# Key turns ahead of row blocks, output turns ahead of key turns, and samples' steps spread over the retention heads

**Profiler page.** The page is one execution under the profiler, slowest core; times in us unless marked ns, Lnnn a source line. Parts: engine busy times, 40 slices in busy tenths (PEclk is TensorE's granted clock), DMA queues, the critical chain, the costliest instruction groups (busy, mean ns, idle before and its releaser), DMA issues.

```text
span 2760.1 us, 57205 instructions; the slowest of 8 cores (2742.8 to 2760.1 us)
## 1 busy us (share of the span) xinstructions
PE 2480.8 (90%) x19930; PEld 1295.7 (47%) x19930; DVE 1218.7 (44%) x2265; ACT 1149.8 (42%) x2093; POOL 783.1 (28%) x872
## 2 busy tenths in 40 slices
PE   3888999999899999998989967999998999998898
PEld 0244455555555555555545534444443445554443
DVE  0245465544644555446544453223226534343323
ACT  0246445455454454554545533555122233332222
POOL 2023333223323342233322532332104212122123
PEclk8989999999999999999999988999999999999899
DMA  9764423433244333342342363774304130232334
GB/s 217 226 178 107 70 48 80 46 72 70 36 78 66 55 82 36 77 67 49 78 53 58 84 96 107 184 207 153 42 1 48 17 47 13 54 66 50 104 92 130
DMA packets 330310, 230.75 MB, mean 84 GB/s; under 512 B 188898, under 2 KB 294734, under 8 KB 327974
## 3 DMA queue, kind: packets, MB, share of 16 engines
q1 hardware_dynamic: 211140, 167.64, 21.4%
q0 software_dynamic: 118896, 59.45, 17.9%
HBM read 205.47 MB, written 64.48 MB: 98 GB/s over the span
## 4 chain that ended last, share of the span: by engine, by line
PE 69%; DVE 9%; issue 7%; ACT 5%; DMA 4%; SPq 3%; POOL 1%; DVEq 0%; another core or an unknown queue 0%; ACTq 0%; POOLq 0%
PE pair L766 19%; PE pair L1525 8%; PE pair L780 5%; PE pair L2560 4%; PE pair L1797 4%; DVE pair L1077 4%; PE pair L2211 3%; PE pair L1933 3%; PE pair L823 3%; PE pair L849 3%; PE pair L362 2%; PE pair L2204 2%; PE pair L2218 2%; DMA hT<-w_out_e 2%; SPq L283 2%
## 5 line engine op out<-in xcount | busy, mean ns | idle before, releaser
L1077 DVE SCALAR_TENSOR_TENSOR pair<-T,pair 128x512 f32<-128x512 bf16 x704 | 453.7, 691 | 457.2 <-PE pair L823 439.7
L977 ACT ACTIVATE pT<-pair 128x1024 bf16<-128x1024 f32 x352 | 360.2, 1023 | 527.8 <-DVE pair L1077 520.0
L766 PE MATMUL pair<-hT,w 128*128 128x512 bf16 x2048 | 495.6, 387 | 52.9 <-ACT V L957 41.8
L766 PEld LDWEIGHTS pair<-hT,w 128*128 128x128 bf16 x2048 | 184.2, 99 | 270.8 <-issue 79.4
L780 PE MATMUL pair<-w,hT 128*128 128x256 bf16 x2048 | 250.5, 277 | 8.3 <-DVE sf L1169 3.8
L766 PE MATMUL pair<-hT,wg 128*128 128x512 bf16 x1024 | 224.6, 379 | 0.0
L780 PEld LDWEIGHTS pair<-w,hT 128*128 128x128 bf16 x2048 | 193.6, 99 | 45.2 <-issue 14.3
L1525 PE MATMUL pair<-hT,yt 128*128 128x512 bf16 x896 | 196.7, 379 | 0.0
L823 PE MATMUL pair<-qT,kT 64*128 64x64 bf16 (+3 forms) x3456 | 149.6, 213 | 8.1 <-issue 7.6
L766 PEld LDWEIGHTS pair<-hT,wg 128*128 128x128 bf16 x1024 | 98.7, 98 | 119.9 <-issue 4.0
L1236 POOL TENSOR_SCALAR tconv<-U,PT,PT 128x512 f32<-128x512 f32 x64 | 50.2, 784 | 369.2 <-DVE U L1096 369.2
(11 more groups left out here) (292 smaller groups left out, 3700.7 us busy)
## 6 DMA issues: line engine op xcount, KB each, us to landing
xbuf<-xp POOLq DMA_DIRECT2D x32, 512.0 KB, 7.1
V<-VN SPq DMA_DIRECT2D x32, 512.0 KB, 5.8
xbuf<-xp SPq DMA_DIRECT2D x32, 512.0 KB, 5.1
yt<-Ysc SPq DMA_DIRECT2D x14, 1024.0 KB, 5.8
hT<-ada_w_e SPq DMA_DIRECT2D x48, 256.0 KB, 6.5
w<-w_in_e POOLq DMA_DIRECT2D x48, 256.0 KB, 7.7
hT<-ada_w_o SPq DMA_DIRECT2D x48, 256.0 KB, 5.6
VN<-V SPq DMA_DIRECT2D x16, 512.0 KB, 2.7
```

Source lines behind the costliest of these rows:

```text
L766: i = e.matmul(p[:, :], lhsT=W[:, k, c0:c0 + 128], rhs=hT[:, k, t0:t0 + 512], start=k == 0, stop=k == 7)
L977: e.activation(out=l.pT[J % 3].rearrange("p h n -> p (h n)"), in_=pair[J % 2][:, :], func=AF.Exp).then_inc(*l.exp.up(J))
L1077: i = e.scalar_tensor_tensor(out=v, in0=t, scalar=float(SLOPES[2 * g + hh] * DIL[kind[1]]), in1=v, op0=ALU.mult, op1=ALU.add)
```

**Old kernel.**

| | before |
|---|---|
| time, median of 3 | 2794.62 us (2764.19 to 2805.32) |
| the profiled execution's own time | 2761.59 us |
| its span | 2760.1 us |
| TensorE (PE) busy | 2480.8 us, 90% |
| VectorE (DVE) busy | 1218.7 us, 44% |
| ScalarE (ACT) busy | 1149.8 us, 42% |
| granted TensorE clock, mean | 0.965 of full speed |

**Computes.**

```python
# layer 0: h = rmsnorm(x) * (1 + scale) + shift; z = h @ w_in; conv and window attention; then
out = concat([y_a, y_b]) @ w_out;  x = x + gate * out
# layer 1, mixer D, per head, chunks of 128 tokens; a sample is one chunk of one token
def retention_chunk(state, q, k, v, log_g):
    scores = einsum('bihk,bjhk->bhij', q, k) * decay
    inner = einsum('bhij,bjhv->bihv', scores, v)
    cross = einsum('bihk,bhkv->bihv', q, state) * exp((t + 1) * log_g)
    new_state = exp(L * log_g) * state + einsum('bjhk,bjhv->bhkv', k * exp((L - 1 - t) * log_g), v)
    return new_state, inner + cross
o = o * rsqrt(mean(o * o, axis=-1) + EPS);  y_d = o * silu(gd)
```

**Change tried.** In the attention stage the slots of two units put the turn first, and in the last half head the `e` tiles start five slots later. In output projection 0 the turns of normed rows and their evictions come one tile later. In retention the output's turn stands ahead of the key turn on TensorE, and its copy ahead of the key copy on VectorE. The samples' segments are six instead of four, a segment's sum and its gating stand in steps of their own, head 2's stand in steps 1 to 6 of head 3, and head 3's own, its projection too, in steps 8 to 14; its last turn follows the first tile of output projection 1.

```diff
-    FULL = ["cg3", "xv3", "K0", "K1", "cg0", "xv0", "K2 T0", "bg0", "K3", "cg1", "xv1", "K4 T1", "bg1", "K5", "cg2", "xv2", "K6 T2",
-            "bg2", "K7", "q0", "bg3", "q1 T3", "q2", "q3"]
-    LAST = ["cg3", "xv3", "cg0", "xv0", "bg0", "cg1", "xv1", "bg1", "e0", "cg2", "e1", "xv2", "e2", "bg2", "e3", "bg3", "e4", "e5",
-            "e6", "e7", "", "", "", ""]
+    FULL = ["cg3", "xv3", "K0", "K1", "cg0", "xv0", "T0 K2", "bg0", "K3", "cg1", "xv1", "T1 K4", "bg1", "K5", "cg2", "xv2", "T2 K6",
+            "bg2", "K7", "q0", "bg3", "T3 q1", "q2", "q3"]
+    LAST = ["cg3", "xv3", "cg0", "xv0", "bg0", "cg1", "xv1", "bg1", "cg2", "xv2", "", "bg2", "bg3", "e0", "e1", "e2",
+            "e3", "e4", "e5", "e6", "e7", "", "", ""]
...
                     o0_tile_pe(e, ti, half, part)
-            if sub and t2:
-                turned(t2 - 1)
+            if not sub and t2 > 1:
+                turned(t2 - 2)
+        turned(NTI // 2 - 2)
...
-            if ti % 2 and ti >= 3:
-                evicted(ti // 2 - 1)
+            if ti % 2 == 0 and ti >= 4:
+                evicted(ti // 2 - 2)
             normed(ti)
+        evicted(NTI // 2 - 2)
         evicted(NTI // 2 - 1)
...
+    SEGS = ["states", "more", "out", "sum", "y", "turn"]
+
     def tail_at(hd, n):
-        if hd and n in (2, 5, 8, 11):
-            return (2, 5, 8, 11).index(n) + 1
+
+        if hd < 3 and n == 15:
+            return hd, "proj"
+        if hd in (1, 2) and n in (2, 5, 8, 9, 10, 11):
+            return hd - 1, SEGS[(2, 5, 8, 9, 10, 11).index(n)]
+        if hd == 3 and 1 <= n <= 6:
+            return 2, SEGS[n - 1]
+        if hd == 3 and n in (8, 10, 11, 12, 13, 14):
+            return 3, (["proj"] + SEGS)[(8, 10, 11, 12, 13, 14).index(n)]
         return None
...
-            if seg == 0:
+            if seg == "proj":
                 sample_proj_pe(e, "d", hd, WD[hd % 2], 1024, d.t_pe, lambda k: d.t_act.at(("z",) + k))
-            elif seg in (1, 2):
-                if seg == 1:
+            elif seg in ("states", "more"):
...
             if n == 14 and hd + 1 < 4:
                 seed(hd + 1)
+            if x >= 1:
+                turn_y(x - 1)
             if x + 1 < NX:
                 turn_keys(x + 1)
                 if n % 4 in (1, 2):
...
                 gates(x + 1)
                 scores(x + 1)
-            if x >= 1:
-                turn_y(x - 1)
-            seg = tail_at(hd, n)
-            if seg:
-                tail(hd - 1, seg)
-            if n == 15:
-                tail(hd, 0)
+            if tail_at(hd, n):
+                tail(*tail_at(hd, n))
         turn_y(NX - 1)
-        for seg in (1, 2, 3, 4):
-            tail(3, seg)
...
+            elif seg == "sum":
                 e.wait_ge(*d.t_dve.at(("ss", hd)))
                 rstd_act(e, d.sf[:, 0:1], 256, d.t_act, hd)
-            elif seg == 4:
+            elif seg == "turn":
...
                 e.tensor_reduce(out=d.sf[:, 0:1], in_=s_w1, axis=AX.X, op=ALU.add).then_inc(*d.t_dve.up(("ss", hd)))
+            elif seg == "y":
                 e.wait_ge(*d.t_act.at(("rstd", hd)))
                 e.wait_ge(*(d.t_pe.at(("y", hd - 1)) if hd else c.t_pe.at(("y", 3))))
                 e.scalar_tensor_tensor(out=s_y2, in0=d.o4, scalar=d.sf[:, 0:1], in1=sg2, op0=ALU.mult, op1=ALU.mult).then_inc(*d.t_dve.up(("y", hd)))
...
                 keys(x + 1)
+            if x >= 1:
+                turned_y(x - 1)
             if x + 1 < NX:
                 turned_keys(x + 1)
-            if x + 1 < NX:
                 mask(x + 1)
-            if x >= 1:
-                turned_y(x - 1)
             if n == 0 and hd:
                 final(hd - 1)
-            seg = tail_at(hd, n)
-            if seg:
-                tail(hd - 1, seg)
-            if n == 15:
-                tail(hd, 0)
+            if tail_at(hd, n):
+                tail(*tail_at(hd, n))
         gated(NX - 1)
         turned_y(NX - 1)
         final(3)
-        for seg in (1, 2, 3, 4):
-            tail(3, seg)
...
+            if ti == 0:
+                e.wait_ge(*d.t_dve.at(("y", 3)))
+                to_ysT_pe(e, "d", 3, s_y2, 2, d.t_pe, d.t_act.at(("y", 3)))
...
+        e.wait_ge(*d.pe.at(("g", 63)))
```

More of the change, by code:

```diff
@@ L2172, in tail @@
         def tail(hd, seg):
-            if seg == 0:
+            if seg == "proj":
                 sample_proj_pe(e, "d", hd, WD[hd % 2], 1024, d.t_pe, lambda k: d.t_act.at(("z",) + k))
-            elif seg in (1, 2):
-                if seg == 1:
+            elif seg in ("states", "more"):
+                if seg == "states":
                     e.wait_ge(*d.t_dve.at(("ksel", hd)))
-                for s in ((0, 1), (2, 3))[seg - 1]:
+                for s in (0, 1) if seg == "states" else (2, 3):
                     for kc in range(2):
@@ L2181, in tail @@
                         e.matmul(p[:, 0:256], lhsT=d.ksel[0:NS, s, kc * 128:(kc + 1) * 128], rhs=zs1[0:NS, 512:768], start=True, stop=True).then_inc(*d.t_pe.up(("ts", hd, s, kc)))
-                if seg == 2:
+                if seg == "more":
                     p = take(e, ("d", "tq", hd), d.t_dve.at(("qsel", hd)))
@@ L2186, in tail @@
                     i.then_inc(*d.t_pe.up(("tq", hd)))
-            elif seg == 3:
+            elif seg == "out":
                 p = take(e, ("d", "os", hd), d.t_act.at(("o4", hd)))
@@ L2193, in tail @@
                 i.then_inc(*d.t_pe.up(("os", hd)))
-            else:
+            elif seg == "turn":
                 e.wait_ge(*d.t_dve.at(("y", hd)))
@@ L2369, in d_act @@
                 gates(x + 1)
-            seg = tail_at(hd, n)
-            if seg:
-                tail(hd - 1, seg)
-            if n == 15:
-                tail(hd, 0)
-        for seg in (1, 2, 3, 4):
-            tail(3, seg)
+            if tail_at(hd, n):
+                tail(*tail_at(hd, n))
+        tail(3, "turn")
     def d_dve(e):
         def tail(hd, seg):
-            if seg == 0:
+            if seg == "proj":
                 e.wait_ge(*d.t_act.at(("z", hd, 512)))
```

**Predicted.** TensorE was taken as the bound, busy 2481 of 2760 us. Gains 40 + 12 + 0 + 22 + 7 = 81 us, less 10, about 70 from 2762: 2692 us profiled; median after 2703 us, between 2672 and 2748.

**Outcome.** New time over old: 0.961, so faster.

The kernel after takes 2715.47 us (median of 6 executions, 2660.56 to 2899.8) against 2781.22 us before (median of 6, 2759.18 to 2809.22). The ratio is 0.961, with a 95% interval of 0.954 to 0.968: some 108 of 2762 us are gone.

A forecast was written before the change was run, and what follows sets the result against it.

The forecast's parts named there:

- Attention heads: Attention heads: with the key turn first, the next projection follows a short VectorE copy; waits of 41.8 and 10.5 us shrink, counted 40.
- Taking 12 of 52 us off for new waits: Attention heads: other row blocks still alternate over the same two banks, so only 40 of 52 us were counted.
- Last half head: Last attention head: output tiles start five slots later, behind their weights' transfer; of a 13.8 us wait, 12 counted.
- Output projection 0: Output projection: its one wait of 7.8 us is the last turn's, which stays; gain 0.
- Retention: Retention: 22 us from the key turn's 28.9 us of waits (16 usual, 6 long), plus 7 from the last head's serial end.
- The turn was to fill the 0.27 us wait: Retention: the output's turn, put first, fills the usual step's 0.27 us wait, 58 times: 16 us.
- Spreading the samples' steps and taking in the serial end: Retention: spreading samples' steps removes perhaps half the longer waits, 6 us; the last head's serial end gives 7.
- The 10 us held back for waits that come up elsewhere: Whole kernel: 10 us taken off the sum of 81 us for waits that come up elsewhere, leaving about 70.
- The rival, a denser TensorE that is granted less clock: Whole kernel: clock 0.93 instead of 0.965 adds some 93 us of matmuls, about 2815 us; slower by over 2%: chance 0.03.

**Why the forecast had the direction and missed a third of the size.**

The kernel became 4% faster because TensorE, which bounds it, waits less, and because it is granted the full clock for more of the time (0.977 of it on average in place of 0.965). Of 105.9 us gained on one core, 78.9 are idle time and 27.0 busy time, with the same instructions; 43.2 lie in the attention heads and 40.8 in retention, 12.6 in the last half head and 9.6 in output projection 0. The forecast had the waits. That its median of 2703 us lies near the measured 2715 is luck: it put the gain of the profiled execution at about 70 us (2762 to 2692) where the spans show 106, and the two lowest executions took 2661 us, below its range of 2672 to 2748.

**Attention heads: forecast 40 us, measured 43.** The reason given was right: with the row block ahead of the key turn, the next projection takes the bank of a row block that ScalarE has still to evict. With only the key turns moved the kernel took 0.985 of its time (0.981 to 0.990), and the projections' wait for that eviction, 36.0 to 50.4 us on the cores of before, was 3.6 to 5.5 us. With the same order of instructions but the two banks of each such pair exchanged, that wait was back at 32.1 to 42.2 us, a new one of 14.7 to 23.2 us stood at the key turn, and the time was at 1.002 of before. So what was gained is not the earlier key turn but which buffer the next taker gets. Taking 12 of 52 us off for new waits was somewhat too little: idle time fell by 35.8 us, and 7.4 us of busy time made up for it. The Trainium skill (PSUM — Partial Sum Buffer, section "Summary: rules for kernel authors") tells authors to have a matmul write to another bank than the one being read, and to guard by bank with semaphores. This kernel's takes do so, and the wait is what such a guard costs when the next bank is one still being read.

**Last half head: forecast 12 us, measured 12.6**, and 10.6 us on the median core with that part alone: the output tiles no longer wait for their weights.

**Output projection 0: forecast 0, measured 9.6 us on this core, 6.7 on the median core.** This step failed. The row of the profile gave one wait of 7.8 us and not when it fell; it was taken for the last turn's. The trace of before has it at 1710.8 us, before the first turn, where nothing but early tiles lay between the normed row and its turn. With the turns one tile later, alone, the stage took 216.3 us in place of 223.0.

**Retention: forecast 29 us, measured 40.8.** This was the mis-sized term. It was the sum of two.

The turn was to fill the 0.27 us wait of each of 58 steps, 16 us in all. With only the output's turn moved the stage lost 16.4 us, but neither kind of step gained 0.27. A plain step (one without queries or samples' work) fell from 4.15 or 4.19 us to 3.83, because the output's turn had held a gap of 0.24 us of issue ahead of its weights in the old place, and the key turn still waits 0.15 us in the new one. A step that also holds queries, as two of every four do, has no such gap and fell by 0.12 us only (5.65 to 5.53). In both kinds the gain is the time that the turn took in its old place, not the wait that it fills; that the sum came out is luck. The long waits only moved, from the key turn (15.3 us) to the output's turn (15.7 us).

Spreading the samples' steps and taking in the serial end was to give 6 + 7 = 13 us. Alone it gave 26.2. Idle time was right (14.8 us on one core); what failed is that only idle time was summed. On that core busy time fell as well, from 358.5 to 345.4 us with the same instructions, at a granted clock of 0.99 instead of 0.95. Behind some long waits matmuls ran at the lower of TensorE's two clock levels, 1.2 GHz in place of 2.4: eight of them took 3.51 us behind a wait of 2.65 us, and 1.89 us in a usual step.

**The 10 us held back for waits that come up elsewhere were right, for idle time.** The attention heads, the last half head and retention gave 35.8 + 11.2 + 23.2 = 70.2 us of idle time, where 81 less 10 were forecast; waits did come up in place of the old ones. What the forecast lacked are the 7.7 us of idle time in output projection 0 and the 27 us by which TensorE's busy time fell (2480.8 to 2453.8 us), which no term held.

**The rival, a denser TensorE that is granted less clock, did not come.** The clock rose, from 0.965 to 0.977 on this core. In retention it was the long waits that went with a lower clock, not the density. The rival's price did not follow from the forecast's own median either: 93 us on top of 2703 are 2796, not 2815.

**What to carry to other kernels.**

Where buffers are taken from a short ring, look at which user's buffer the next taker gets, and let a quickly evicted user stand in front of it; the order of two neighbours can matter only through that. Price a wait ahead of TensorE with the matmuls behind it: look whether their mean is above that of the same matmuls elsewhere, for here a wait of 2.65 us cost 1.6 us more behind it. Price a filler by the time that it took in its old place, and do so for each kind of step: here it was 0.36 us in one and 0.12 in the other. Look up when a single long wait happens before deciding whose it is.

**What the runs showed of the hardware that was not expected.**

Behind a wait of 2.65 us on TensorE the eight 512-column matmuls took 439 ns each in place of 236 (3.51 and 1.89 us for eight). The length of the wait alone does not tell: behind one of 1.71 us eight took 3.47 us, behind one of 2.26 us 1.89. In the serial end of retention of the kernel before, with waits of 2.79, 0.73 and 4.36 us, the granted clock was 0.73 over 29.6 us. Two kernels with the same instructions in the same order on every engine differed by 1.7% (1.0024 and 0.9853 of before) through the choice between two PSUM banks alone.
